# Normalised rows regrouped through DRAM and turned by VectorE in 32x32 blocks, in place of TensorE's transposes

### Which function is being tuned?

```python
    mix = jnp.concatenate([y_conv, y_ssm, y_att], axis=-1) @ w_out[l]
    h_mid = h + g1 * mix
    h_new = h_mid + g2 * moe_ffn(modulate(rms_norm(h_mid, norm2_g[l]), sh2, sc2),
                                 router_w[l], ...)
def moe_ffn(x, router_w, ...):
    scores = jax.nn.sigmoid(t.astype(jnp.float32) @ router_w.astype(jnp.float32))
```

### What does the change do?

In blocks 0 to 5 (`NVT` is 6) TensorE transposes nothing. ScalarE copies the rows, scaled by `rstd`, from `wide` (the residual rows) into a new buffer `xb`, in an order in which the 32-wide pieces of equal place stand together. `xb` lies in the last 256 columns of each row of `tT`, which belong to block 7. Two DMAs store it to `xb_d` in DRAM in pieces of 1 KB; four DMAs load it back, so that each group of 32 partitions holds one group of feature columns; VectorE turns it in 32x32 blocks straight into `tT`, and ScalarE modulates `tT` in place. Blocks 6 and 7 are transposed by TensorE as before. TensorE's order changes: for the new blocks, block `pp` is routed after the third quarter of block `pp + 2` and folded after the fourth; block 5 is routed after the first quarter of block 7. VectorE turns block `pp` after `add_mix(pp + 1)`. The semaphores `K_done` and `shared_scaled` are merged into `K_out` and `prod_done`.

```diff
+        xb = cut(20992, KD, SEQ)[:, :, SEQ - BLK:SEQ]
+        xb_d = nc.dram_tensor("xb_d", [SEQ, D], F32).ap()
+        NVT = NPP - 2
...
             def load_xo(pp):
                 if pp < 2:
                     sp.wait_ge(yt_ps, 8)
-                else:
-                    sp.wait_ge(t2_ps, 4 * (pp - 1))
...
                 sp.dma_start(x2_d[pp * BLK:(pp + 1) * BLK, 0:D].rearrange("(t p) d -> p t d", p=P), xo[:, pp % 2])\
                     .then_inc(x2_stored, 16)
+                if pp < NVT:
+                    sp.wait_ge(xb_done, pp + 1)
+                    for t in range(TPB):
+                        sp.dma_start(xb_d[(TPB * pp + t) * P:(TPB * pp + t + 1) * P, :].rearrange("p (r c) -> p r c", c=BLK),
+                                     xb[:, 4 * t:4 * (t + 1)]).then_inc(xb_stored, 16)
+                    sp.wait_ge(xb_stored, 32 * (pp + 1))
+                    for r in range(4):
+                        sp.dma_start(xb[32 * r:32 * (r + 1)], xb_d[pp * BLK:(pp + 1) * BLK, r * BLK:(r + 1) * BLK]
+                                     .rearrange("(i b) c -> b i c", b=32)).then_inc(blocks_in, 16)
                 if pp + 2 < NPP:
                     sp.wait_ge(x2_stored, 16 * (pp + 1))
                     load_xo(pp + 2)
...
             for pp in range(NPP):
-                for q in range(4):
-                    act.wait_ge(t2_ps, 4 * pp + q + 1)
-                    for i in range(2):
-                        k = 2 * q + i
-                        ins = act.activation(tT[:, k, pp * BLK:(pp + 1) * BLK], PS[4 + q % 2][:, i * BLK:(i + 1) * BLK],
-                                             ACT.Identity, scale=scale2[:, k:k + 1], bias=mod2[:, k:k + 1])
+                if pp < NVT:
+                    act.wait_ge(x2_scaled, pp + 1)
+                    if pp >= 1:
+                        act.wait_ge(blocks_turned, pp)
+                    for t in range(TPB):
+                        ins = act.activation(xb[:, 4 * t:4 * (t + 1)].rearrange("p r (k a) -> p k r a", a=32),
+                                             wide(TPB * pp + t).rearrange("p k (r a) -> p k r a", a=32), ACT.Copy,
+                                             scale=rstd[:, t:t + 1])
+                    ins.then_inc(xb_done, 1)
+                    statistics(pp + 1)
+                    act.wait_ge(blocks_turned, pp + 1)
+                    for k in range(KD):
+                        v = tT[:, k, pp * BLK:(pp + 1) * BLK]
+                        ins = act.activation(v, v, ACT.Identity, scale=scale2[:, k:k + 1], bias=mod2[:, k:k + 1])
                     ins.then_inc(t2_out, 1)
-                if pp + 1 < NPP:
-                    statistics(pp + 1)
+                else:
...
                 act.wait_ge(part_ps, pp + 1)
                 if pp >= 2:
                     act.wait_ge(lg_ps, pp - 1)
...
                 dve.wait_ge(std2_done, pp + 1)
+                if 1 <= pp <= NVT:
+                    dve.wait_ge(xb_done, pp)
                 link(dve.reciprocal(rstd[:, :], ss[:, pp % 2]))
...
+            def turn_blocks(pp):
+                dve.wait_ge(blocks_in, 64 * (pp + 1))
+                dst = tT[:, :, pp * BLK:(pp + 1) * BLK].rearrange("p k (i b) -> p i k b", b=32)
+                for i in range(8):
+                    ins = dve.transpose(dst[:, i], xb[:, i].rearrange("p (k a) -> p k a", a=32))
+                ins.then_inc(blocks_turned, 1)
             for pp in range(NPP):
                 add_mix(pp)
+                if 1 <= pp <= NVT:
+                    turn_blocks(pp - 1)
...
-            for pp in range(NPP):
+            for pp in range(1, NPP + 1):
                 for q in range(4):
-                    if pp + 1 < NPP:
-                        project_out(pp + 1, q)
-                    if q == 0 and pp >= 1:
-                        route(pp - 1)
-                    if q == 2 and pp >= 1:
-                        fold(pp - 1)
-                    if q >= 1:
-                        turn_x2(pp, q - 1)
-                turn_x2(pp, 3)
+                    if pp < NPP:
+                        project_out(pp, q)
+                    if pp - 1 < NVT:
+                        if q == 2 and pp >= 2:
+                            route(pp - 2)
+                        if q == 3 and pp >= 2:
+                            fold(pp - 2)
+                    else:
+                        if q == 0:
+                            route(pp - 2)
+                        if q == 2:
+                            fold(pp - 2)
+                        if q >= 1:
+                            turn_x2(pp - 1, q - 1)
+                if pp - 1 >= NVT:
+                    turn_x2(pp - 1, 3)
             route(NPP - 1)
             fold(NPP - 1)
```

More of the change, by code:

```diff
@@ L297, in block_kernel @@
         K_out = sem("K_out")
-        K_done = sem("K_done")
         mats_stored = sem("mats_stored")
@@ L334, in block_kernel @@
         part_ps, part_out = sem("part_ps"), sem("part_out")
+        xb_done, xb_stored, blocks_in, blocks_turned = (sem(n) for n in ("xb_done", "xb_stored", "blocks_in", "blocks_turned"))
         x2_stored, cst_in, c_ps = sem("x2_stored"), sem("cst_in"), sem("c_ps")
@@ L340, in block_kernel @@
         shy_ps, ysh_out = sem("shy_ps"), sem("ysh_out")
-        gate_done, shared_scaled, base_stored = sem("gate_done"), sem("shared_scaled"), sem("base_stored")
+        gate_done, base_stored = sem("gate_done"), sem("base_stored")
         xg_in = [sem(f"xg_in{i}") for i in range(ROWS_IN)]
@@ L445, in store_mats @@
             def store_mats():
-                sp.wait_ge(K_done, 1)
+                sp.wait_ge(K_out, 9)
                 for ri in range(2):
@@ L539, in _ @@
             sp.wait_ge(shu_ps, TB)
-            sp.wait_ge(prod_done, TB)
+            sp.wait_ge(prod_done, TB + 1)
             for e in range(RING):
@@ L693, in _ @@
             pool.wait_ge(x2_stored, 16 * NPP)
-            pool.wait_ge(t2_ps, 4 * NPP)
+            pool.wait_ge(t2_ps, 8)
             def product(tb):
@@ L700, in _ @@
             pool.wait_ge(wglu_wsh_in, 32)
-            pool.tensor_tensor(wsh[:, 2], wsh[:, 2], g2bc, ALU.mult).then_inc(shared_scaled, 1)
+            pool.tensor_tensor(wsh[:, 2], wsh[:, 2], g2bc, ALU.mult).then_inc(prod_done, 1)
             for tb in range(TB):
@@ L926, in _ @@
             for pp in range(NPP):
-                for q in range(4):
-                    act.wait_ge(t2_ps, 4 * pp + q + 1)
-                    for i in range(2):
-                        k = 2 * q + i
-                        ins = act.activation(tT[:, k, pp * BLK:(pp + 1) * BLK], PS[4 + q % 2][:, i * BLK:(i + 1) * BLK],
-                                             ACT.Identity, scale=scale2[:, k:k + 1], bias=mod2[:, k:k + 1])
-                    ins.then_inc(t2_out, 1)
-                if pp + 1 < NPP:
-                    statistics(pp + 1)
+                if pp < NVT:
[12 more added lines that the diff above has]
+                        ins = act.activation(v, v, ACT.Identity, scale=scale2[:, k:k + 1], bias=mod2[:, k:k + 1])
+                    ins.then_inc(t2_out, 1)
+                else:
+                    for q in range(4):
+                        act.wait_ge(t2_ps, 4 * (pp - NVT) + q + 1)
+                        for i in range(2):
+                            k = 2 * q + i
+                            ins = act.activation(tT[:, k, pp * BLK:(pp + 1) * BLK], PS[4 + q % 2][:, i * BLK:(i + 1) * BLK],
+                                                 ACT.Identity, scale=scale2[:, k:k + 1], bias=mod2[:, k:k + 1])
+                        ins.then_inc(t2_out, 1)
+                    if pp + 1 < NPP:
+                        statistics(pp + 1)
                 act.wait_ge(part_ps, pp + 1)
@@ L951, in _ @@
                 if tb >= 2:
-                    act.wait_ge(prod_done, tb - 1)
+                    act.wait_ge(prod_done, tb)
                 act.activation(sl2[:, tb % 2], PS[tb % 2], ACT.Silu)
@@ L1243, in skip_mats @@
                         pk("d_skip")[0:GH, :].unsqueeze(2).to_broadcast([GH, NG, GH]), ALU.mult))
-                tt(Kfull[:, :, P - GH:P], Kfull[:, :, P - GH:P], skip, ALU.add).then_inc(K_done, 1)
+                tt(Kfull[:, :, P - GH:P], Kfull[:, :, P - GH:P], skip, ALU.add).then_inc(K_out, 1)
             modulate_xT(0)
@@ L1973, in turn_x2 @@
             def turn_x2(pp, q):
-                if pp == 0 and q == 0:
-                    pe.wait_ge(z_out, 8)
                 pe.wait_ge(x2_scaled, pp + 1)
-                job = 4 * pp + q
+                job = 4 * (pp - NVT) + q
                 if job >= 2:
-                    pe.wait_ge(t2_out, job - 1)
+                    pe.wait_ge(t2_out, NVT + job - 1)
                 for i in range(2):
@@ L1987, in route @@
             def route(pp):
-                pe.wait_ge(t2_out, 4 * (pp + 1))
+                pe.wait_ge(t2_out, pp + 1 if pp < NVT else NVT + 4 * (pp - NVT + 1))
+                if pp == 0:
+                    pe.wait_ge(z_out, 8)
```

(6 more changed lines are left out.)

### What does the profiler show before the change?

How to read it: one execution, slowest core, us unless ns; L and a number is a source line. 1 busy time by engine, 2 the same in 40 slices (tenths; PEclk the granted TensorE clock), 3 DMA queues, 4 the chain that set the end, 5 groups by cost and what they waited for, 6 DMA issues and landing times.

```text
span 1931.4 us, 27291 instructions
## 1 busy us (share of the span) xinstructions
PE 1799.4 (93%) x9177; PEld 1217.5 (63%) x9177; DVE 965.1 (50%) x1860; ACT 531.9 (28%) x1345; POOL 544.0 (28%) x678
## 2 busy tenths in 40 slices
PE   6887999999968999998999998898999999999998
PEld 1755777777746666665644444446767777777775
DVE  8645233333246788885322212784544455555454
ACT  1201111011015566663121213102322233333332
POOL 0296000000014455652000000112244444444552
PEclk9998999999989999999999999898999999999999
DMA  8314000100034330003111112139888899889740
GB/s 326 131 72 118 30 25 25 47 25 4 0 115 160 128 127 28 19 28 145 56 44 66 74 57 80 35 154 292 253 251 229 245 272 251 240 239 251 180 122 11
DMA packets 93603, 239.28 MB, mean 124 GB/s; under 512 B 14304, under 2 KB 44000, under 8 KB 88736
## 3 DMA queue, kind: packets, MB, share of 16 engines
q0 software_dynamic: 31408, 98.86, 19.8%
q1 hardware_dynamic: 48352, 132.37, 19.3%
q10 hardware_dynamic: 13712, 6.31, 1.1%
HBM read 174.03 MB, written 79.71 MB: 131 GB/s over the span
## 4 chain that ended last, share of the span: by engine, by line
PE 76%; DMA 9%; DVE 7%; issue 2%; ACT 2%; SPq 1%; POOLq 1%; POOL 0%; ACTq 0%; DVEq 0%
PE banks L2117 13%; PE banks L1969 11%; PE banks L1657 11%; PE banks L2125 6%; PE banks L1762 5%; DMA out<-arena 4%; PE banks L1842 3%; PE banks L2091 3%; PE banks L1855 3%; PE banks L1771 3%; DVE arena L1004 3%; PE banks L2030 2%; DMA arena<-x_d,arena 1%; DVE arena L1154 1%; PE banks L2043 1%
## 5 line engine op out<-in xcount | busy, mean ns | idle before, releaser
L2117 PE MATMUL banks<-arena 128*128 x1520 | 347.2, 382 | 0.0
L2117 PEld LDWEIGHTS banks<-arena 128*128 128x128 f32 x1520 | 284.0, 192 | 35.5 <-issue 0.3
L1657 PE MATMUL banks<-arena 128*128 128x256 f32 x1056 | 237.4, 387 | 8.4 <-DVE arena L1004 5.3
L1004 DVE TENSOR_TENSOR arena<-arena 128x256 f32<-128x256 f32 (+10 forms) x345 | 234.4, 708 | 15.0 <-PE banks L2050 6.9
L736 POOL DMA_INDIRECT out<-arena x95 | 152.2, 1602 | 318.3 <-DMA out<-arena 202.3
L1657 PEld LDWEIGHTS banks<-arena 128*128 128x128 f32 x1056 | 204.3, 194 | 38.1 <-DVE arena L1004 5.7
L1969 PE MATMUL banks<-arena 128*128 128x512 f32 x512 | 224.8, 594 | 0.0
L966 ACT ACTIVATE arena<-banks,mod,scale 128x128 f32<-128x128 f32 x380 | 142.8, 456 | 222.9 <-PE banks L2091 186.7
L1004 DVE TENSOR_TENSOR arena<-banks,arena 128x512 f32<-128x512 f32 (+1 forms) x85 | 53.9, 640 | 251.9 <-PE banks L1969 168.1
L2125 PE MATMUL banks<-arena 128*128 x380 | 178.6, 592 | 0.5 <-ACT arena L974 0.5
L1969 PEld LDWEIGHTS banks<-arena 128*128 128x128 f32 x512 | 95.3, 190 | 112.4 <-issue 110.0
(11 more groups left out here) (258 smaller groups left out, 2294.6 us busy)
## 6 DMA issues: line engine op xcount, KB each, us to landing
arena<-in_w_exp SPq DMA_DIRECT2D x32, 1536.0 KB, 9.4
arena<-in_w_mod SPq DMA_DIRECT2D x12, 2048.0 KB, 8.1
arena<-in_x SPq DMA_DIRECT2D x16, 1024.0 KB, 5.0
x_d<-arena SPq DMA_DIRECT2D x8, 1024.0 KB, 4.0
arena<-in_w_in SPq DMA_DIRECT2D x2, 3072.0 KB, 20.4
tab_d<-arena POOLq DMA_DIRECT2D x16, 288.0 KB, 2.8
arena<-tab_d POOLq DMA_DIRECT2D x16, 288.0 KB, 3.2
out<-arena SPq DMA_DIRECT2D x9, 512.0 KB
```

Of the source, the lines that this page charges most:

```text
L1004: return dve.tensor_tensor(o, x, z, op)
L1657: mm = pe.matmul(bank, w_in[:, k, col:col + P], xnT[:, b % 2, k], start=(k == 0), stop=(k == KD - 1))
L2117: mm = pe.matmul(PS[4 + n % 2][:, 0:2 * EF], xT[:, n % 2, k], w, start=(k == 0), stop=(k == KD - 1))
```

### What were the times without the change?

| | before |
|---|---|
| median of the timed runs | 1930.84 us |
| profiled execution, its time | 1933.27 us |
| profiled execution, its span | 1931.4 us |
| TensorE matmul busy | 1799.4 us, 93% |
| VectorE busy | 965.1 us, 50% |
| ScalarE busy | 531.9 us, 28% |
| GpSimd busy | 544.0 us, 28% |
| mean granted clock of TensorE | 0.976 |

### Did it help?

The edit cost 0.62% of the run time.

| | before | after |
|---|---|---|
| median of the timed runs | 1930.06 us (4 runs, 1928.84 to 1931.13) | 1943.92 us (4 runs, 1942.08 to 1946.27) |
| ratio, 95% interval | | 1.0062, 1.0036 to 1.0089 |
| profiled execution, its span | 1931.4 us | 1939.7 us |
| first quarter of the projection to first matmul of the shared expert | 952.78 to 1212.53: 259.75 us | 951.84 to 1220.81: 269.0 us |
| all the rest of the span | 1671.7 us | 1670.7 us |

The change makes the kernel slower, by 13.9 us; the interval runs from 6.9 to 17.2 us (0.0036 and 0.0089 of 1930.06). The two traces put 9.2 us of it into the stage that the change touches, the second row from the bottom ("the stage" from here on), and nothing outside.

The account below looks back on a forecast made before the run. The prediction took TensorE to set the pace: -10.6 us for removed transposes, +13.5 for block 5's wait and +2.5 for the clock make +5.4, with 2 us added for excess. Likeliest 1938 us, range 1929 to 1953.

Parts of the forecast that it names:

- Removing TensorE's transposes gives back 10.6 us: On TensorE in the projection stage: sixteen transposes fewer in each of six blocks, 6 x 1.76 = 10.6 us, all on the path.
- The replacement chain takes 21 us: From a projection's end: start about 1 us, copies 2.2, store 4.8, load 6, VectorE's turns 2.8, modulations 3.9; about 21 us.
- The chain starts late: ScalarE, in order, copies block pp's rows only after block pp-1 is routed and folded, about 1 us after a projection ends.
- Blocks 1 to 4, routed three quarters later, are just hidden: TensorE routes these blocks after three further quarters, 20.6 to 21 us, which just hides the 21 us chain without slack.
- 2 us for the excess: Added to the sum, since any excess of the chain over 21 us counts five times.
- Block 5, routed one quarter later, waits once for 13.5 us: Block 5 is routed after one quarter only, 7 us, so TensorE idles about 13.5 us once and everything behind shifts.
- the clock costs 2.5 more: After TensorE's idle stretch the granted clock stands at 0.50 while matmuls already run, costing another 2.5 us.
- The sum, 5.4 us: For the whole kernel: -10.6 + 13.5 + 2.5 = +5.4 us, before the 2 us added for excess.
- The strongest way to the other side: 1 KB pieces move like a bare transfer, round trip 6 us less, last wait 7.5, clock holds: 1927.7 us; faster 0.12.

### Why was the prediction right, and where its sizes were off?

The forecast was slower, 1938 us in a range of 1929 to 1953; the kernel took 1943.92 us against 1930.06. The main cause is one wait: TensorE stood idle for 14.4 us ahead of the routing of block 5, whose rows were still on their way through DRAM, VectorE and ScalarE, and then ran 2.7 us slower at half clock. With that routing moved behind the third quarter of block 7, and nothing else changed, the kernel took 1929.18 us, ratio to before 0.999 (0.9972 to 1.0009), where the changed kernel on the same chip took 1946.08. "The stage" below is the time from the first quarter of the projection to the first matmul of the shared expert, 259.75 us before and 269.0 after.

- **Removing TensorE's transposes gives back 10.6 us, all of it on the path.** Right, a little large. With the turning left out of the six blocks altogether the stage was 7.6 us shorter although it held a wait of 2.53 us: a gain of 10.1 us, or 1.7 for each block instead of 1.76.
- **The replacement chain takes 21 us from a projection's end.** It took 21.7 us (1154.33 to 1176.06). The round trip through DRAM was put at 10.8 us and took 12.1 (store issued at 1157.06, VectorE's turns at 1169.20); the load was the part sized too small, 6 us put and 7.4 measured. The start was put at 1 us and took 0.5. Copies (2.2 put, 2.18 measured), turns (2.8, 2.73) and modulations (3.9, 4.04) were right. For the turns the Trainium skill, page "Vector Engine (DVE) Microarchitecture Reference", section "The reshape front-end and per-opcode configuration", says that the 32x32 transpose sustains one element per cycle per lane; the trace has 0.34 us for each turn of 256 elements, half of the 0.69 us that VectorE takes for 512 elements of a product, and no run here varied the size.
- **The chain starts late, since ScalarE takes the rows of a block only after the block before it has been routed and folded.** Right. With ScalarE's copy moved ahead of that wait, the wait of block 5 fell from 14.4 to 7.04 us, those of blocks 1 to 4 vanished, and the kernel took 1933.90 us.
- **Blocks 1 to 4, routed three quarters later, are just hidden, with no slack; 2 us for the excess.** Right in kind. That the first trace met the size, 2.0 us for the four waits, is luck: they summed to 3.6 us in a second trace and to 5.7 in the kernel with the routing of block 5 moved. They follow how long each transfer happens to take.
- **Block 5, routed one quarter later, waits once for 13.5 us, and the clock costs 2.5 more.** 14.4 and 2.7 us in one trace, 14.0 and 2.3 in the next.
- **The sum, 5.4 us and 2 for the excess,** was too small; this is the step that missed. The forecast of 7.4 us stands against 9.2 in the stage and 13.9 between the medians. The wait of block 5 (0.9 us more), the gain (0.5 less) and the clock (0.2 more) make most of the difference in the stage. There the measured terms close: -10.1 + 2.0 + 14.4 + 2.7 = 9.0 against 9.2, and with the copy moved -10.1 + 7.0 + 2.5 = -0.6 against -0.6. Two thirds of the 13.9 us are thus placed. The other 4.7 us are in no trace: outside the stage the changed kernel took 1670.7 and 1672.7 us, the kernel before 1671.7 and 1678.1. The pair of traced executions differed by 8.8 us only: the kernel before took 1933.27 us in its own, 3.2 above its median, and the changed kernel 1942.08, 1.8 below its median. The 9.2 us lie inside the interval of 6.9 to 17.2 us, so the rest may be scatter or longer short waits in the other executions; this stays open. The added transfers are not its cause: put into the kernel before, with nobody waiting, they left it at 0.9996 (0.9983 to 1.0009).
- **The strongest way to the other side: a round trip 6 us shorter than put.** It was 1.3 us longer.

### What carries over to other kernels?

Work moved off the busiest engine pays only if its result is there when that engine, in its order, comes to the instruction that reads it: find, for every block, the last link and the place in the queue where it is needed, the first and the last block above all. Here four blocks waited 2.0 us between them, and the one routed too early cost 17.1 us, more than the whole gain of 10. A long chain wants its first step ahead of unrelated waits in the queue of the engine that starts it; moving one copy hid a round trip of 12 us. No run has both remedies, the later routing and the earlier copy, so whether the gain can be kept whole is not shown.

### What did the runs show that I had not expected?

- How much the short waits scatter: the same routing of block 3 waited 0.87, 1.73 and 3.11 us in three traces with the same chain, and behind the idle 3.11 us the routing ran at half clock (1.94 us for 1.07, granted clock 0.50).
- How little the extra traffic mattered: six blocks with a store and a reload of 1 MB each left the stage of the kernel before at 259.75 us. In the changed kernel the older transfers, issued right behind the loads, landed 2.4 and 5.4 us later than before, and no engine waited for them; whether they in turn lengthen the loads, whose last part took 5.4 to 6.9 us with them and 5.3 to 5.5 without, no run separates.
- How much single executions differ: the kernel before ranged from 1921.29 to 1938.71 us in 20 runs on one chip, more than the effect studied here.
